# The last scale and bias of a LayerNorm: from ScalarE and GpSimd to one VectorE operation, in a mixture-of-experts kernel

### Which function is being tuned?

```python
def grouped_moe(x, w_router, router_bias, w1, w3, w2):
    ...  # route: top-1 group, top-2 experts; tokens sorted by expert into blocks of 128 rows
    def expert_block(args):
        xb, e = args
        hid = jax.nn.silu(xb @ w1[e]) * (xb @ w3[e])
        return hid @ w2[e]
    ybuf = lax.map(expert_block, (xbuf.reshape(n_blocks, EXPERT_BLOCK, d), blk_e))
    ...
    return jnp.sum(y, axis=1)          # the two experts of a token, weighted by their gates

h = layer_norm(x, ln_in_g, ln_in_b)                  # 2048 tokens x 1024, float32
h = layer_norm(ALPHA * h + mixer(h), ln1_g, ln1_b)   # pool and convolution heads
h = layer_norm(ALPHA * h + grouped_moe(h), ln2_g, ln2_b)
# layer_norm: (x - mean) * rsqrt(var + eps) * g + b
```

### Which lines change?

ScalarE's `final_scale` (arow = nrow * frstd) and GpSimd's `orow = arow + b_2` are replaced by one VectorE operation, `final_bias`, arow = nrow * frstd + b_2, issued for block b - 2 in VectorE's turn b, ahead of `final_sums(b - 1)`. The store reads arow. The last two blocks get theirs after the loop. Tile orow and its semaphore are gone, and nblocks has one more column for the block number that the last turn needs.

```diff
@@ scalar
-            def final_scale(b):
-                act.wait_ge(s_fr, b + 1)
-                if not (isinstance(b, int) and b == 0):
-                    act.wait_ge(s_fo, b)
-                act.wait_ge(s_fm, b + 1)
-                nc.scalar.mul(arow[:], nrow[:], frstd[:]).then_inc(s_fn, 1)
...
-                if not (isinstance(b, int) and b < 2):
-                    final_scale(b - 2)
                 act.wait_ge(s_w3, b + 1)
...
@@ vector
+            def final_bias(b):
+                dve.wait_ge(s_fr, b + 1)
+
+                dve.wait_ge(s_on, b + 1)
+                dve.wait_ge(s_fm, b + 1)
+                V.scalar_tensor_tensor(out=arow[:], in0=nrow[:], scalar=frstd[:], in1=b_2[:],
+                                       op0=ALU.mult, op1=ALU.add).then_inc(s_fn, 1)
...
                 with dve.If(ends > 0):
                     units_lo(e_of + 1, 1)
+                if prev is not None:
+                    final_bias(dve.value_load(nblocks[0:1, 3:4], min_val=NE - 3, max_val=NB - 3))
+                elif not (isinstance(b, int) and b < 2):
+                    final_bias(b - 2)
                 if not first:
                     final_sums(b - 1 if prev is None else prev)
...
+            final_bias(dve.value_load(nblocks[0:1, 2:3], min_val=NE - 2, max_val=NB - 2))
             final_sums(nb1)
             final_rows(nb1)
+            final_bias(nb1)
@@ gpsimd, final_put
                 G.tensor_copy(out_now[:], put_last[:, bass.ds(b, 1)]).then_inc(s_on, 1)
+                pool.wait_ge(s_on, b + 1)
                 pool.wait_ge(s_fn, b + 1)
-                G.tensor_tensor(orow[:], arow[:], b_2[:], ALU.add).then_inc(s_fo, 1)
-                pool.wait_ge(s_on, b + 1)
-                pool.wait_ge(s_fo, b + 1)
                 carry(pool, s_pool_past)
-                G.indirect_dma_start(out_rows, ..., orow[:], None,
+                G.indirect_dma_start(out_rows, ..., arow[:], None,
```

More of the change, by code:

```diff
@@ L144, in build @@
         table = sb("table", [P, 2, NBP], I32)
-        nblocks = sb("nblocks", [P, 3], I32)
+        nblocks = sb("nblocks", [P, 4], I32)
         half = sb("half", [P, 1])
@@ L287, in build @@
         arow = e("arow", [P, D])
-        orow = e("orow", [P, D])
         acc = [ctx.enter_context(nc.psum_tensor(f"acc{i}", [P, 512], F32)) for i in range(4)]
@@ L390, in build @@
         s_fn = sem("final_normed")
-        s_fo = sem("final_rows")
         s_store = sem("stored")
@@ L935, in _ @@
             hid_hi(nb - 1)
-            final_scale(act.value_load(nblocks[0:1, 2:3], min_val=NE - 2, max_val=NB - 2))
-            final_scale(act.value_load(nblocks[0:1, 1:2], min_val=NE - 1, max_val=NB - 1))
         @block.vector
@@ L1306, in _ @@
             ch.link(V.tensor_scalar(nblocks[:, 1:2], end[:, NE - 1:NE], -1.0, None, ALU.add))
+            ch.link(V.tensor_scalar(nblocks[:, 3:4], end[:, NE - 1:NE], -3.0, None, ALU.add))
             V.tensor_scalar(nblocks[:, 2:3], end[:, NE - 1:NE], -2.0, None, ALU.add).then_inc(s_tab, 1)
@@ L1541, in final_put @@
                 G.tensor_copy(out_now[:], put_last[:, bass.ds(b, 1)]).then_inc(s_on, 1)
+                pool.wait_ge(s_on, b + 1)
                 pool.wait_ge(s_fn, b + 1)
-                G.tensor_tensor(orow[:], arow[:], b_2[:], ALU.add).then_inc(s_fo, 1)
-                pool.wait_ge(s_on, b + 1)
-                pool.wait_ge(s_fo, b + 1)
                 carry(pool, s_pool_past)
-                G.indirect_dma_start(out_rows, bass.IndirectOffsetOnAxis(ap=out_now[:, 0:1], axis=0), orow[:], None,
+                G.indirect_dma_start(out_rows, bass.IndirectOffsetOnAxis(ap=out_now[:, 0:1], axis=0), arow[:], None,
                                      bounds_check=SEQ - 1, oob_is_err=False).then_inc(s_store, 16)
```

### What did one profiled run look like?

One profiled execution on the slowest core, in us unless ns is written; L12 is line 12 of the kernel. 1 busy time (PEld: TensorE's weight loads), 2 busy tenths in 40 slices (PEclk: granted clock), 3 DMA queues, 4 the chain that ended last, 5 costly groups with the idle time before them and its releaser, 6 DMA issues. The chain is left out here.

```text
span 1404.9 us, 20108 instructions
## 1 busy us (share of the span) xinstructions
PE 1325.2 (94%) x6396; PEld 1110.7 (79%) x6397; DVE 937.1 (67%) x1208; ACT 508.9 (36%) x527; POOL 512.1 (36%) x497
## 2 busy tenths in 40 slices
PE   4999999999999999953999999999999999999994
PEld 4888888888888888853788888888888888888883
DVE  6768487666766665577377777666666667776573
ACT  2423234323432243130344443343343334433341
POOL 1001011011011110021156666656556646676564
PEclk9999999999999999975999999999999999999997
DMA  9525444654456344344366766645535536666311
GB/s 271 157 85 164 142 132 157 187 156 119 164 160 178 95 155 173 137 184 160 118 230 247 250 242 245 201 142 205 203 128 210 209 128 213 245 239 241 134 59 55
DMA packets 156418, 243.07 MB, mean 173 GB/s; under 512 B 18896, under 2 KB 84960, under 8 KB 156384
## 3 DMA queue, kind: packets, MB, share of 16 engines
q1 hardware_dynamic: 118624, 154.15, 33.7%
q0 software_dynamic: 28976, 71.36, 14.3%
q10 hardware_dynamic: 8784, 17.12, 3.5%
HBM read 211.63 MB, written 65.01 MB: 197 GB/s over the span
## 5 line engine op out<-in xcount | busy, mean ns | idle before, releaser
L463 PE MATMUL acc<-ring_hi 128*128 128x512 f32 (+1 forms) x800 | 308.2, 385 | 4.4 <-DVE ring_lo L995 4.4
L465 PE MATMUL acc<-ring_hi,ring_lo 128*128 128x512 f32 (+1 forms) x800 | 305.6, 382 | 0.0
L464 PE MATMUL acc<-ring_lo,ring_hi 128*128 128x512 f32 (+1 forms) x800 | 305.3, 382 | 0.0
L463 PE MATMUL acc<-ring_hi,xt_hi 128*128 128x512 f32 x640 | 253.7, 396 | 3.6 <-DVE xt_lo L1319 3.4
L465 PE MATMUL acc<-ring_hi,xt_lo 128*128 128x512 f32 x640 | 250.1, 391 | 0.0
L464 PE MATMUL acc<-ring_lo,xt_hi 128*128 128x512 f32 x640 | 249.9, 390 | 0.0
L1424 POOL TENSOR_TENSOR rstd<-vareps,half 128x1 f32<-128x1 f32 x32 | 46.7, 1459 | 461.8 <-DVE vareps L962 461.8
L463 PEld LDWEIGHTS acc<-ring_hi 128*128 128x128 f32 x800 | 151.4, 189 | 32.5 <-DVE ring_lo L995 4.8
L465 PEld LDWEIGHTS acc<-ring_hi,ring_lo 128*128 128x128 f32 x800 | 151.2, 189 | 29.1
L464 PEld LDWEIGHTS acc<-ring_lo,ring_hi 128*128 128x128 f32 x800 | 151.5, 189 | 27.9
L728 ACT CAST ring_hi<-stage_x 128x2048 fp32r<-128x2048 f32 x64 | 119.5, 1917 | 77.4 <-PE acc L465 77.0
(11 more groups left out here) (224 smaller groups left out, 1841.4 us busy)
## 6 DMA issues: line engine op xcount, KB each, us to landing
stage_x<-in_exp_w SPq DMA_DIRECT2D x64, 1024.0 KB, 4.9
stage<-in_w_in SPq DMA_DIRECT2D x64, 512.0 KB, 5.3
stage<-in_exp_w SPq DMA_DIRECT2D x32, 1024.0 KB, 5.9
stage<-in_w_out SPq DMA_DIRECT2D x32, 512.0 KB, 5.0
h_scratch<-hres POOLq DMA_DIRECT2D x16, 512.0 KB, 3.0
sum_scratch<-hres ACTq DMA_DIRECT2D x16, 512.0 KB, 3.6
hrow<-in_x POOLq DMA_DIRECT2D x12, 512.0 KB, 4.7
h_scratch<-hrow POOLq DMA_DIRECT2D x12, 512.0 KB, 3.0
```

The costliest lines, as they stand in the source:

```text
L463: nc.tensor.matmul(dst, w_hi, x_hi, start=start, stop=False)
L464: nc.tensor.matmul(dst, w_hi, x_lo, start=False, stop=False)
L465: return nc.tensor.matmul(dst, w_lo, x_hi, start=False, stop=stop)
```

### What were the times without the change?

| what | value |
|---|---|
| time, median of 3 runs | 1409.94 us (1404.34 to 1411.39) |
| time of the profiled execution | 1406.44 us |
| its span in the profile | 1404.9 us |
| TensorE matmuls busy | 1325.2 us, 94% of the span |
| VectorE busy | 937.1 us, 67% |
| ScalarE busy | 508.9 us, 36% |
| GpSimd busy | 512.1 us, 36% |
| mean granted TensorE clock | 0.976 of full speed |

### Faster or slower?

The edit cost 0.53% of the run time.

The changed kernel took 1416.85 us (median of 8 runs, 1413.82 to 1421.14), the kernel before 1410.4 us (1404.34 to 1412.28). The ratio, estimated over the runs, is 1.0053, with a 95% interval of 1.004 to 1.0066 (the two medians alone give 1.0046): slower by half a per cent, above the range that was given. The span of the profiled execution is 1413.9 us against 1404.9 us.

The account below looks back on a forecast made before the run. The prediction took TensorE to bound the kernel. With about 2 us gained in the tail and 1 us put on stalls, it forecast 1408.5 us, range 1402 to 1416.

Parts of the forecast that it names:

- TensorE sets the time, and what ScalarE and GpSimd lose is off the path: Expert stage: TensorE is the bound, so taking 1.15 us a block from ScalarE and 2.39 us or more from GpSimd saves nothing.
- The new VectorE operation fits into a wait in an ordinary block: Ordinary block, ahead of the sums: an operation like the 1.27 us nrow one falls into VectorE's 4.12 us wait for TensorE.
- The tail gets 2 us shorter: Tail, from the root's end to the store's issue: 2.4 us instead of 4.5 us, about 2 us less, a real gain.
- VectorE runs a little freer with GpSimd's add gone: Weight splits on VectorE: they should run a little freer without GpSimd's 3.87 us add beside them; no gain in time given.
- In a turn with splits the gather starts some 4.5 us after the last split: Block that splits weights: VectorE reaches the sums at 1344.10, and the token-row gather starts at about 1348.6 instead of 1345.36.
- It lands some 4 us after its start, and so it just holds: Same block: the gather lands at 1352.8, TensorE wants the rows at about 1353.6; later turns miss by a few tenths.
- Stalls of 1 us in all: Whole kernel: 1 us allowed in total for the stalls.
- The way that was named as the strongest to the slower side: Gather 1 us later under weight loads, TensorE waiting 0.8 us in each of 15 expert changes: about 1420 us; slower overall 0.18.

### Why was the prediction wrong?

The main cause of the slower time: GpSimd issues its transfers in order, and the gather of the next block's rows stood behind the store, which now waits for VectorE. In 13 turns VectorE reaches its new operation only after 9 us of weight splits. The gather then starts 4.3 to 5.4 us ahead of the moment at which TensorE is ready for the rows, instead of 7.1 us or more, and needs 4.9 to 6.5 us to land, so TensorE waits for it, 10.6 us in all. With only GpSimd's order changed, so that the gather is issued first, the kernel took 1401.15 us instead of 1416.85 us, the 36 turns of the expert stage took 15.7 us less, and TensorE was busy in 600.00 of 600 us instead of 590.41. In the kernel before these turns took 3 us more than in that version, so against it the change made them 12.8 us longer, and the tail gave 2 us back.

- **TensorE sets the time, and what ScalarE and GpSimd lose is off the path.** Right. ScalarE's busy time fell from 508.9 to 465.2 us and GpSimd's from 512.1 to 371.4 us, and no time came of it in the turns.
- **The new VectorE operation fits into a wait in an ordinary block.** Right: ordinary turns away from a wait stay at 17.69 us. With the gather issued first, the same 40 operations on VectorE left TensorE without a wait in the stretch of 600 us. With the operation added to the kernel before and read by nobody, the time did rise to 1412.15 us, a ratio of 1.0022 (1.0004 to 1.0039), mostly in four turns that wait for the low part of the hidden rows, which the changed kernel doesn't show.
- **The tail gets 2 us shorter.** Right: 2.40 us from the root to the store's issue, where it was 4.47 us.
- **VectorE runs a little freer with GpSimd's add gone.** Right in what it does: two splits that took 6.70 us beside that add take 4.49 us. What it is worth alone no run shows; with the gather issued first the 36 turns took 638.40 us, and 641.34 us in the kernel before.
- **In a turn with splits the gather starts some 4.5 us after the last split.** Right: 4.46 us (1354.51 to 1358.97).
- **It lands some 4 us after its start, and so it just holds.** This is the step that failed. The lead was about right: TensorE was to be ready 5.0 us after the gather's start, and was so after 4.3 to 4.6 us in seven of the 14 turns and after 5.3 to 5.4 us in the other seven. The landing was priced too low. The price was taken from another gather, the sums' in the tail, which has no VectorE operation beside it. In the turns that wait, 5.2 to 6.5 us passed in all but one from the start to the transposes. The kernel before already had such a case, its one listed wait for this gather: 7.28 us from start to transposes (1203.85 to 1211.13) with an issue of 1.04 us and the DMA engines 0.99 busy. It could have been read before the forecast. In the changed kernel up to a microsecond of the landing goes with the issue itself, 2.03 us instead of 1.04 us, beside the operation that makes nrow: with that operation held back the issue took 1.04 us and the gathers waited for landed 0.8 us sooner on average, after 4.2 to 5.8 us, and the one waiting turn of the changed kernel with a short issue (1.29 us) had only 4.88 us from start to transposes. But a short issue doesn't make a quick landing: with the new operation ahead of the second weight's split the issue took 1.04 us and the landing 6.0 to 7.8 us in the turns that waited, with the DMA engines 0.83 to 0.98 busy instead of 0.63 to 0.75. Traffic of the weight loads may be the rest, though the busy share alone doesn't sort the turns (0.66 to 0.98 went with the 4.2 to 5.8 us above); no run took that apart.
- **Stalls of 1 us in all.** Wrong by the same step, and by one more: the turn behind a listed wait is some 0.3 us longer too, for a reason that no run shows. The 36 turns grew by 12.8 us. The way that was named as the strongest to the slower side, a gather 1 us later than reckoned and 0.8 us in each change of expert, is what came: 13 waits of 0.82 us on average. The forecast held it unlikely, although its own sum left only 0.8 us between landing and use, with a landing time known from one sample.

On the long issues the rows come first: the store's took 4.42 or 2.22 us when it began during the first of two splits, with the new operation put ahead of them, and 1.04 us in the changed kernel, and the gather's took 2.03 us when it began during the operation that makes nrow. The Trainium skill, "SBUF — State Buffer", section "Who interferes with whom", says that a VectorE instruction with two SBUF inputs contends with a GpSimd instruction that reads SBUF. By that rule the splits and nrow, which have two SBUF inputs each, hold up an indirect issue, whose indices lie in SBUF, and the trace agrees: the gather's issue ended at 1361.00, 0.91 us after nrow's operation. The same section tells of a probe in which `tensor_tensor` did not stall a DMA, and infers the reason; here the splits, which are `tensor_tensor`, had the store's issue at 2.22 or 4.42 us, and for these indirect transfers the measurement decides.

The 1.76 us by which the loop's first transposes came sooner in the changed kernel are not to be put down to the change: in the profiled executions of the six kernels here they came at 728.23 to 734.29 us, though the mixer is the same in all.

### What carries over to other kernels?

When work moves from an engine that waits for nobody to one that is sometimes busy, look at every transfer that stands behind the result in the issuing engine's order, and work out its lead in the worst turn, not in the usual one. A store may be late and nobody minds, a gather may not: issue the gather first. And if a lead comes out within a microsecond of the landing time, take that time from the same transfer with the same neighbours, above all from the turns of the trace in which it was waited for, or count the stall as the likely case.

### What did the runs show of the hardware that was not expected?

An indirect transfer's issue on GpSimd takes 1.0 to 1.1 us alone. One that begins while VectorE runs an operation with two SBUF inputs ends some 0.9 us after that operation does: 2.03 us for one begun during nrow's (end at 1361.00, nrow's at 1360.09), and as little as 1.29 us for one begun late in it. An issue was not held by nrow's operation when that began after it, nor when it had begun less than 0.1 us before it: with nrow held back until the root, 15 gathers of the sums began 0.07 to 0.08 us after nrow's operation and their issues took 1.1 us.

With two splits in a row the issue began 1 us into the first of them in all 14 turns of the kernel with the new operation ahead of the second weight's split. In 6 it ended 0.9 us after the first split (2.22 us), in 8 only 0.9 us after the second (4.42 us, end at 1248.77, the split's at 1247.85). What decides between the two isn't known. So releasing GpSimd 4 us sooner, into those splits, brought the gather forward by 1 us in eight turns and 2 us in six, and the kernel from 1416.85 to 1414.1 us.
